# Latent attention with values as the stationary operand, and another order of work around the delta-rule inverse

## What was changed

In the attention each tile of probabilities is divided by its row sum on VectorE while queries still lie on partitions, and transposed after that; ScalarE copies three of four transposed tiles into free slots of the weight ring (VectorE the shortest). The value product takes the values as the stationary operand and the probabilities as the moving one, two heads to a bank, and delivers features on partitions, so the 16 output transposes are dropped. Scores run five steps ahead of the value product instead of three, over six tiles of probabilities instead of three. The scans of the decays move from ahead of the loop into it. In the delta rule the grams are written ahead of the token transposes; the retention's last multiplications, the split of the first two output slabs and a low-rank product move beside or behind the inverse.

```diff
-        T_OWNER = ("act", "dve", "act", "dve")
+        T_OWNER = ("dve", "act", "act", "act")
+        P_TILES = 6
# TensorE, attention
-                for u in range(len(units) + 3):
+                for u in range(len(units) + 5):
...
-                    if 0 <= u - 2 < len(units):
-                        w = u - 2
-                        pe.wait_ge(*taken(("s", l, w)))
+                    if 0 <= u - 3 < len(units):
+                        w = u - 3
+                        pe.wait_ge(rows_scaled, cnt.next(rows_scaled))
                         b = group(("t", l, w), T_OWNER[w % NT])
...
-                        b = group(("pv", l, hd), "dve")
-                        for i in range(NT):
-                            p = probabilities(hd, i)
-                            for j in range(i + 1):
-                                mm = pe.matmul(b[:, i * 64:(i + 1) * 64], p[:, j * P:(j + 1) * P],
-                                               A(39 + j)[:, 0, hd * 64:(hd + 1) * 64], ...)
+                        b = group(("pv", l, pair_of), "act")
+                        for j in range(NT):
+                            for e in range(2):
+                                hd = 2 * pair_of + e
+                                mm = pe.matmul(b[64 * e:64 * e + 64, j * P:T], A(39 + j)[:, 0, hd * 64:(hd + 1) * 64],
+                                               turned(l, hd)[:, j, j * P:T], start=(j == 0), stop=(j == NT - 1))
...
-                pe.wait_ge(*taken(("pv", l, MLA_H - 1)))
-                for m in range(4):
-                    b = group(("ot", l, m), "act")
-                    for i in range(NT):
-                        mm = pe.transpose(b[:, i * P:(i + 1) * P], A(43 + i)[:, 0, m * P:(m + 1) * P], cst("ident"))
# TensorE, delta rule
+                gram("L", "act", Af, Bf)
+                gram("N", "dve", Bf, Af)
+                gram("M", "dve", Kf, Af)
                 pe.wait_ge(values_ready, cnt.next(values_ready))
                 for n, src in enumerate((14, 33, 35, 27)):
...
-                gram("L", "act", Af, Bf)
-                gram("N", "dve", Bf, Af)
-                gram("M", "dve", Kf, Af)
-                low_rank(l, 2, slice(64, 128))
...
+                    if n == last - 1:
+                        low_rank(l, 2, slice(64, 128))
# ScalarE
+                    w = u - 4
+                    if 0 <= w < MLA_H * NT and T_OWNER[w % NT] == "act":
+                        act.wait_ge(psum_ready, finished(("t", l, w)))
+                        i = w % NT
+                        f(turned(l, w // NT)[:, 0:i + 1, i * P:(i + 1) * P],
+                          bank(("t", l, w))[:, 0:(i + 1) * P].rearrange("p (j t) -> p j t", t=P),
+                          ACT.Copy).then_inc(cnt.up(act_released), 1)
+                    if u >= 6 and (u - 6) % 8 == 7:
+                        copy_out(("pv", l, (u - 6) // 8), A(4 + (u - 6) // 8)[:, 0, :])
...
-                for m in range(4):
-                    copy_out(("ot", l, m), A(4 + m)[:, 0, :])
...
-                prepare(f"out{l}_0")
-
+                for e in range(2):
+                    copy_out(("L", l, e), A(17 + e)[:, 0, :])
...
+                    if n == 2:
+                        prepare(f"out{l}_0", 1)
...
+                prepare(f"out{l}_0")
# VectorE
+                between = {2 * NT: lambda: decay_scan(0), 4 * NT: lambda: decay_scan(1), 6 * NT: decay_before}
...
-                        tt(A(43, 4)[:, :, hd * 64:(hd + 1) * 64], b[:, 0:NT * 64].rearrange("p (i d) -> p i d", d=64),
-                           stat[:, 3, w - NT + 1:w + 1][:, :, None].broadcast_to((P, NT, 64)),
-                           MUL).then_inc(cnt.up(dve_released), 1)
+                        dve.wait_ge(*taken(("s", l, w)))
+                        dve.reciprocal(stat[:, 3, w:w + 1], stat[:, 2, w:w + 1]).then_inc(cnt.up(dve_done), 1)
                         dve.wait_ge(cnt.sem, cnt.value)
+                        ts(probabilities(w), probabilities(w), stat[:, 3, w:w + 1], None, MUL).then_inc(cnt.up(rows_scaled), 1)
+                    if u in between:
+                        between[u]()
...
+                beside = {(0, 0): lambda: retention_output(0), (0, 1): lambda: retention_output(1),
+                          (2, 1): lambda: prepare(f"out{l}_0", 1)}
```

More of the change, by code:

```diff
@@ L444, in two_blocks @@
         bias_ready = sem("bias_ready")
+        rows_scaled = sem("rows_scaled")
         ret_rope_ready = sem("ret_rope_ready")
@@ L532, in gla_mix, with q_tile, probabilities, turned @@
             return m // 2 + 4 * (m % 2)
-        T_OWNER = ("act", "dve", "act", "dve")
[L536 to L541, removed]
+        T_OWNER = ("dve", "act", "act", "act")
+        P_TILES = 6
+        def q_tile(hd):
+            return (hd + MLA_H // 2) % MLA_H
+        def probabilities(u):
+            return A(47 + u % P_TILES)[:, 0, 0:(u % NT + 1) * P]
+        def turned(l, hd):
+            side = (ring_high_plain, ring_low_plain)[hd % 2]
+            slot = (split_index[f"q_nope{l}"] + hd // 2) % SLOTS
+            return side[:, slot, :].rearrange("p (j t) -> p j t", t=T)
         def finished(key):
@@ L708, in mla @@
                             pe.wait_ge(qrope_ready, cnt.next(qrope_ready))
-                        gemm(("s", l, u), "act", rows, [q96[0:MLA_QK, hd, i * P:(i + 1) * P]],
+                        gemm(("s", l, u), "act", rows, [q96[0:MLA_QK, q_tile(hd), i * P:(i + 1) * P]],
                              [k96[0:MLA_QK, hd, 0:(i + 1) * P]], N=(i + 1) * P)
-                    if 0 <= u - 2 < len(units):
-                        w = u - 2
-                        pe.wait_ge(*taken(("s", l, w)))
+                    if 0 <= u - 3 < len(units):
+                        w = u - 3
+                        pe.wait_ge(rows_scaled, cnt.next(rows_scaled))
@@ L714, in mla @@
                         b = group(("t", l, w), T_OWNER[w % NT])
                         for j in range(units[w][1] + 1):
-                            mm = pe.transpose(b[:, j * P:(j + 1) * P], A(47 + w % 3)[:, 0, j * P:(j + 1) * P],
-                                              cst("ident"))
+                            js = slice(j * P, (j + 1) * P)
+                            mm = pe.transpose(b[:, js], probabilities(w)[:, js], cst("ident"))
                         mm.then_inc(psum_ready, 1)
-                    if 0 <= u - 3 < len(units) and (u - 3) % NT == NT - 1:
-                        hd = (u - 3) // NT
-                        for w in range(hd * NT, (hd + 1) * NT):
+                    if u >= 5 and (u - 5) % 8 == 7:
+                        pair_of = (u - 5) // 8
+                        for w in range(8 * pair_of, 8 * pair_of + 8):
@@ L722, in mla @@
                             pe.wait_ge(*taken(("t", l, w)))
-                        if hd == 0:
+                        if pair_of == 0:
                             pe.wait_ge(*taken(("vt", l, NT - 1)))
-                        b = group(("pv", l, hd), "dve")
-                        for i in range(NT):
-                            p = probabilities(hd, i)
-                            for j in range(i + 1):
-                                mm = pe.matmul(b[:, i * 64:(i + 1) * 64], p[:, j * P:(j + 1) * P],
-                                               A(39 + j)[:, 0, hd * 64:(hd + 1) * 64], start=(i == 0 and j == 0),
-                                               stop=(i == NT - 1 and j == i))
+                        b = group(("pv", l, pair_of), "act")
@@ L738, in mla @@
                     gemm(("kks", l, hp), "act", rows, [cst("ones64")], [A(hp)[:, 0, :]])
-                pe.wait_ge(*taken(("pv", l, MLA_H - 1)))
-                for m in range(4):
-                    b = group(("ot", l, m), "act")
-                    for i in range(NT):
-                        mm = pe.transpose(b[:, i * P:(i + 1) * P], A(43 + i)[:, 0, m * P:(m + 1) * P], cst("ident"))
-                    mm.then_inc(psum_ready, 1)
                 if l:
@@ L782, in rwkv @@
                 pe.wait_ge(scan_inputs_ready, cnt.next(scan_inputs_ready))
[L784 to L793, removed]
                 Af, Bf, Kf, Rf = 33, 29, 12, 10
@@ L842, in rwkv @@
                 gram("M", "dve", Kf, Af)
-                low_rank(l, 2, slice(64, 128))
+                pe.wait_ge(values_ready, cnt.next(values_ready))
+                for n, src in enumerate((14, 33, 35, 27)):
+                    if src == 27:
+                        pe.wait_ge(k_carried, cnt.next(k_carried))
+                    for hp in range(2):
+                        b = group(("tok", l, n, hp), "act")
+                        for j in range(NT):
+                            mm = pe.transpose(b[:, j * P:(j + 1) * P], A(src + hp)[:, 0, j * P:(j + 1) * P],
+                                              cst("ident"))
+                        mm.then_inc(psum_ready, 1)
                 last = len(LEVELS) - 1
@@ L1326, in _ @@
                 for m in range(MLA_H // 2):
```

(68 more changed lines are left out.)

## The computation

```python
def mla_mixer(p, positions, q_norm, kv_norm, w_q_up, w_kv_up):   # 8 heads, 64 + 32 wide, values 64
    ...
    def attend(args):
        qn, qr, i = args
        s = (jnp.einsum('bhqd,bkhd->bhqk', qn, k_nope)
             + jnp.einsum('bhqr,bkr->bhqk', qr, k_rope)).astype(jnp.float32) * scale
        s = jnp.where(key_idx[None, :] <= q_idx[:, None], s, -jnp.inf)
        pr = jax.nn.softmax(s, axis=-1).astype(v.dtype)
        return jnp.einsum('bhqk,bkhd->bqhd', pr, v)

def rwkv7_mixer(...):                                            # 4 heads of 64
    ...
    def step(state, inp):
        rt, kt, vt, wt, kkt, at = inp
        sa = jnp.einsum('bhvk,bhk->bhv', state, -kkt)
        state = (state * wt[:, :, None, :] + sa[..., None] * (kkt * at)[:, :, None, :]
                 + vt[..., None] * kt[:, :, None, :])
        return state, jnp.einsum('bhvk,bhk->bhv', state, rt)
    _, y = lax.scan(step, s0, xs)
```

## Where the time went without the edit

| what | value |
|---|---|
| time, median of 3 runs | 2214.17 us (2213.06 to 2217.23) |
| the profiled execution: its time, its span | 2215.99 us, 2214.2 us |
| busy share of the span | TensorE 93%, VectorE 52%, ScalarE 36%, GpSimd 4% |
| chain that ended last, by engine | TensorE 79%, VectorE 11%, ScalarE 7%, issue 3% |

### One profiled run, no edit

How to read it: one execution, slowest core, us unless ns; L and a number is a source line. 1 busy time by engine, 2 the same in 40 slices (tenths; PEclk the granted TensorE clock), 3 DMA queues, 4 the chain that set the end, 5 groups by cost and what they waited for, 6 DMA issues and landing times.

```text
span 2214.2 us, 29462 instructions
## 1 busy us (share of the span) xinstructions
PE 2056.8 (93%) x12698; PEld 1665.6 (75%) x12698; DVE 1157.4 (52%) x1547; ACT 804.8 (36%) x1086; POOL 89.9 (4%) x61
## 2 busy tenths in 40 slices
PE   6998789999999999878799999999999979799886
PEld 5786587888888887648688888887777768588665
DVE  7355645543444535555454334467666642553853
ACT  3245523322223324552332222244545442333232
POOL 4010110000000001012000000000000000200000
PEclk9999999999999999988999999999999989899988
DMA  5220001222322322001022232233222222132010
GB/s 200 105 79 1 31 12 57 95 83 98 114 90 79 110 104 74 6 1 41 21 95 95 85 115 95 73 122 120 76 96 76 95 76 84 41 114 77 1 39 38
DMA packets 25472, 166.81 MB, mean 75 GB/s; under 512 B 2816, under 2 KB 3072, under 8 KB 9472
## 3 DMA queue, kind: packets, MB, share of 16 engines
q1 hardware_dynamic: 25344, 164.93, 21.5%
HBM read 162.82 MB, written 2.10 MB: 74 GB/s over the span
## 4 chain that ended last, share of the span: by engine, by line
PE 79%; DVE 11%; ACT 7%; issue 3%; DMA 0%; POOL 0%; DVEq 0%; SPq 0%; ACTq 0%; POOLq 0%
PE bank L582 22%; PE bank L584 22%; PE bank L583 21%; PE bank L608 4%; PE bank L822 3%; DVE ring_low L1696 2%; PE bank L729 2%; ACT ring_high L1235 1%; PE bank L716 1%; DVE arena L2174 1%; ACT arena L1498 1%; PE bank L1156 1%; PE bank L836 1%; PE bank L791 1%; ACT arena L1353 0%
## 5 line engine op out<-in xcount | busy, mean ns | idle before, releaser
L582 PE MATMUL bank<-arena_split,ring_high 128*128 128x512 f32 x2252 | 892.8, 396 | 57.8 <-DVE ring_low L1696 40.8
L583 PE MATMUL bank<-arena_split,ring_high 128*128 128x512 f32 x2252 | 882.2, 392 | 0.0
L584 PE MATMUL bank<-arena_split,ring_low 128*128 128x512 f32 x2252 | 881.8, 392 | 0.0
L582 PEld LDWEIGHTS bank<-arena_split,ring_high 128*128 128x128 f32 x2252 | 426.4, 189 | 161.9 <-DVE ring_low L1696 35.2
L583 PEld LDWEIGHTS bank<-arena_split,ring_high 128*128 128x128 f32 x2252 | 426.5, 189 | 92.2 <-issue 4.3
L584 PEld LDWEIGHTS bank<-arena_split,ring_low 128*128 128x128 f32 x2252 | 426.1, 189 | 89.6
L1696 DVE TENSOR_TENSOR ring_low<-ring,ring_high 128x2048 fp32r<-128x2048 f32 (+3 forms) x161 | 344.3, 2140 | 160.3 <-ACT ring_high L1235 159.5
L1235 ACT ACTIVATE ring_high<-ring 128x2048 fp32r<-128x2048 f32 (+3 forms) x161 | 284.3, 1768 | 385.6 <-PE bank L584 383.1
L1253 ACT ACTIVATE arena<-bank 128x512 f32<-128x512 f32 x72 | 43.1, 599 | 259.6 <-DVE bank L1677 259.5
L1204 ACT ACTIVATE arena<-bank 128x512 f32<-128x512 f32 (+3 forms) x113 | 58.4, 532 | 182.7 <-PE bank L584 98.0
L1677 DVE TENSOR_TENSOR bank<-bank,rstd 128x512 f32<-128x512 f32 x72 | 50.2, 697 | 89.9 <-PE bank L584 89.9
(11 more groups left out here) (288 smaller groups left out, 1833.0 us busy)
## 6 DMA issues: line engine op xcount, KB each, us to landing
ring<-slabs_in SPq DMA_DIRECT2D x122, 1024.0 KB, 4.9
ring<-slabs_in SPq DMA_DIRECT2D x32, 704.0 KB, 4.1
con<-con_in SPq DMA_DIRECT2D x1, 2176.0 KB, 10.1
h<-x_in SPq DMA_DIRECT2D x4, 512.0 KB, 8.4
out<-h SPq DMA_DIRECT2D x4, 512.0 KB, 2.6
ring<-slabs_in SPq DMA_DIRECT2D x3, 512.0 KB, 3.5
ring<-slabs_in SPq DMA_DIRECT2D x2, 768.0 KB, 4.7
arena<-gates_in SPq DMA_DIRECT2D x1, 1536.0 KB, 8.8
```

The source lines that it names most:

```text
L582: pe.matmul(out, weight[0], right[0], start=start, stop=False)
L583: pe.matmul(out, weight[0], right[1], start=False, stop=False)
L584: return pe.matmul(out, weight[1], right[0], start=False, stop=stop)
```

## Forecast, written ahead of the run

TensorE was taken to set the attention loop's order and alternate with VectorE in the delta rule; 10.2 + 1 + 2.35 - 1 + 2.2 = 14.7 us a layer, 29 us in two, taken as 28: 2186 us, range 2171 to 2203.

## On the chip

The edit hardly moved the run time (-0.44%).

The changed kernel took 2202.39 us (median of 4 runs, 2201.95 to 2209.51) against 2214.45 us for the kernel before, by then a median of 4 runs too; the ratio is 0.9956, with a 95% interval of 0.994 to 0.9972. It became 12.1 us faster, where 28 us were forecast.

The account below looks back on a forecast made before the run.

Parts of the forecast that it names:

- The value product: Attention loop: with values stationary, a pair's 5,120 columns take 2.3 us; 1.28 us saved a head, 10.2 us a layer.
- the scans: Ahead of the attention loop: the scans leave the way there, worth 2.35 us a layer.
- the longer distance between scores and transposes: Attention loop: it holds VectorE's and ScalarE's changed load, and some TensorE waits go; 1 us a layer gained.
- The forecast's way to the other side: Attention loop: if the VectorE, ScalarE, VectorE, TensorE chain sets the pace, 7.5 us a head, near 2222 us; no own chance.
- Behind the loop: After the attention loop: 16 output transposes go, but ScalarE's squares wait for its last output copy; 1 us a layer lost.
- Ahead of the inverse: Delta rule, first token transpose to inverse: masks run beside transposes, 12.6 us falls to some 8.4 us, 4.2 us less.
- The low-rank product: Delta rule: this product, 1.98 us, now falls into an inverse without gaps.
- The net: Delta rule: 4.2 us less ahead of the inverse, against the 1.98 us low-rank product inside it; 2.2 us a layer.

## Looking back

### Why the time fell by 12 us and not by 28

**The main cause: the scans were moved into a loop in which VectorE had no time left for them.** The forecast gave 2.35 us a layer for taking the two scans and the subtraction off the way ahead of the attention loop. This is the step that failed: a term of the sum had the wrong sign, since the forecast put the scans at nothing inside the loop. Ahead of the loop they were mostly hidden: ScalarE's table load ends at 178.94 us, right before the first exponential, and with the scans back in their old place the first exponential came only 0.8 us later, measured from the end of the projections. In the loop they are not hidden at all: a pair of heads took 11.54 and 11.69 us with a piece in each, and 10.43 us without, while the pieces last 1.13 and 1.22 us. With the scans alone put back the kernel took 2192.5 us, against 2199.0 us for the changed kernel timed alongside; the ranges of single times overlap there (2190.2 to 2197.8 and 2191.4 to 2203.4), so the times alone do not show it, but the last stage began 6.6 to 8.8 us earlier and the pairs were shorter in both layers. So the 4.7 us forecast as a gain in two layers were a loss: 5.3 us by the pieces (3.48 us in each loop, less 0.8 us ahead of it), 6.5 us by the medians. That is 10 to 11 of the 16 us that are missing.

The reason given was that both helpers were under half busy in the loop and that the longer distance between scores and transposes would hold the load. A share of busy time did not show it: VectorE was then busy for 66% of the loop (22.84 of 34.4 us), idle beside the value product and last in line for the rest of each pair. The load was also put too low, since VectorE does not only give up two copies a head but takes over the shortest one, at 0.29 us. The forecast's way to the other side, that the chain from engine to engine and not TensorE's work sets the pace, at 7.5 us a head and 2222 us in all, had the mechanism in the second half of each pair and the wrong size: 5.8 us a head were measured.

**The value product was sized rightly.** Forecast was 2.3 us a pair from the retention's product of the same form; 2.38 us were measured. The first products of the two heads both start at 204.16 us in the timeline, so two heads do run side by side. The Trainium skill (TensorEngine Tiling (Array Packing), Overview and Tiling Modes) says that the array can be set up as independent tiles, of which there are two at 128 rows by 64 columns; the trace agrees.

**The loop without the scans also came out as forecast.** 6.68 us less 1.28 us and less 1 us spread over eight heads is 5.28 us a head, 10.56 us a pair; 10.43 us were measured with the scans ahead. Part of that was luck, since two limits seem to meet there: without the scaling, and with the scans still inside, a pair took 10.3 to 10.5 us, on TensorE's work and the last tile's way through mask, exponential and copy. So the scans seem to cost what they do only where the scaling loads VectorE as well; no run leaves out both.

**Behind the loop** the forecast lost 1 us. From the last value product to the first retention tile it took 6.6 us instead of 6.2 us in the first layer, 10.8 instead of 10.1 us in the second: a loss of 0.4 and 0.7 us.

**Ahead of the inverse** of the delta rule 4.2 us of gain a layer were forecast, because some 8.4 us of grams and transposes should be left there, with the masks beside them. Of 12.7 us in the first layer, 10.7 us were left: the last eight transposes wait 2.84 us for VectorE to release the third gram's banks, at the end of its mask work. The low-rank product cost 1.91 us inside the inverse, as forecast (1.98 us). So the term that failed here is the stretch ahead of the inverse, 4.2 us forecast and 2.0 us measured: the masks do not run beside the last transposes but hold them up. The net was forecast as 2.2 us a layer, 4.4 us in two; the delta-rule part alone gave a ratio of 1.0008 (0.9997 to 1.002), no gain in time, though in its profile the last stage began 2.6 us earlier. By the times these are the other 4 us that are missing.

**The last stage, whose code is unchanged, moved by more than most terms.** In the first profile of the changed kernel it took 305.6 us at a granted clock of 0.88; in its second 293.4 us at 0.92, as in the kernel before (293.0 us at 0.92) and in three of the other kernels (293.3 to 293.4 us). The clock has two levels, 1.2 and 2.4 GHz. TensorE was busy for 247.5 of the 293.0 us, and an execution can spend 28 us more at the lower level there (72.6 us for 45.0 us). The Trainium skill (TensorE: Matmul & The Clock Gate, Part 1) says that the gate follows how busy the engine has been of late, and that its observation runs on freely and is not reset at a kernel's start; that fits one kernel showing two lengths here, but no run here shows how the gate looks. From the first profile alone one would have put 12 us of this stage down to the change.

Left open is how the two parts add up. The attention part alone took 2195.4 us (ratio 0.993), the whole change 2202.4 and 2199.0 us (0.9956 and 0.9935); the intervals overlap. In the profiles little is left of the difference: from the first exponential, behind which the two kernels differ, to the last stage 1721.4 us passed with the attention part alone and 1722.7 and 1722.5 us with the whole change. So the delta-rule part brought nothing beside the attention part either.

### What to carry to other kernels

Before small work is moved into a loop, ask which engine the chain runs through at that place, and not how busy the engine is on average: an engine at two thirds can have no free time in the half of a period where it comes last. What such work costs where it stands is the wait that would remain without it, here a table load 0.8 us earlier, and not its length. When operations are written ahead to fill a gap, follow the PSUM banks as well, since the gap can come back as the wait for a bank whose reader stands late in its own order; and compare an untouched stage across profiles before a difference is put down to a change.

### What was not expected of the hardware

The same 1422 TensorE instructions of the last stage took 293.0 to 305.6 us over eight profiles; the length rose by 0.4 to 0.6 us for each us more at half clock, against the kernel before (302.1 us in the kernel without scaling at a clock of 0.89, 297.0 us with the scores further ahead at 0.91).

The scaling of probabilities is cheap for its width: from 128 to 512 columns it grows from 286 to 487 ns, 0.52 ns a column, while the masked minimum on PSUM grows from 293 to 697 ns, 1.05 ns a column. The Trainium skill (VectorE: DVE Perf Modes, The perf-mode tier table) gives a float32 scaling within SBUF a rate of 2x, and float32 operations with an operand in PSUM 1x; the two slopes agree. The minimum also reads a second operand, the mask, so no run here shows that PSUM is the reason. Here the fixed part, the reciprocal of 160 ns before each and the order of the tiles mattered more.
